# A streaming encoder layer on eight cores: spare TensorE products in planned gaps of the first tiles, first weight casts without GpSimd, and a new set of due times

**Profiler page.** The page is one execution under the profiler, slowest core; times in us unless marked ns, Lnnn a source line. Parts: engine busy times, 40 slices in busy tenths (PEclk is TensorE's granted clock), DMA queues, the critical chain, the costliest instruction groups (busy, mean ns, idle before and its releaser), DMA issues.

```text
span 963.9 us, 33913 instructions; the slowest of 8 cores (954.6 to 963.9 us)
## 1 busy us (share of the span) xinstructions
PE 877.2 (91%) x12976; PEld 628.6 (65%) x12976; DVE 658.5 (68%) x1263; ACT 580.0 (60%) x1155; POOL 289.3 (30%) x455
## 2 busy tenths in 40 slices
PE   2786889998999999999999999999999999988964
PEld 2674656665676767777767777776777766766621
DVE  3668576676676777776776777777767777576833
ACT  4434547575666666665666666666666676765532
POOL 3544324122223321222333223222222222320623
PEclk9998799999999999999999999999999999999988
DMA  8999958655766677688576668675666766665972
GB/s 264 338 298 292 234 88 149 125 115 88 135 140 107 130 136 131 118 135 136 97 126 127 112 134 116 127 136 122 122 126 119 124 117 111 164 104 117 146 93 77
DMA packets 281392, 136.85 MB, mean 142 GB/s; under 512 B 259600, under 2 KB 268048, under 8 KB 278032
## 3 DMA queue, kind: packets, MB, share of 16 engines
q1 hardware_dynamic: 271872, 128.31, 65.0%
q0 software_dynamic: 9360, 6.36, 5.6%
HBM read 57.22 MB, written 19.94 MB: 80 GB/s over the span
## 4 chain that ended last, share of the span: by engine, by line
PE 61%; DMA 16%; DVE 6%; SPq 6%; issue 5%; ACT 4%; POOL 1%; DVEq 0%; ACTq 0%; POOLq 0%
PE bk L569 26%; DMA PT<-Pe 11%; PE bk L665 9%; PE bk L564 7%; PE bk L652 5%; PE bk L655 5%; SPq L1182 4%; PE scores L604 3%; PE pv L632 3%; DMA VC<-wa 3%; ACT Pe L787 2%; PE bk L675 2%; PE scores L612 2%; DVE nm L959 1%; DMA late<-late 1%
## 5 line engine op out<-in xcount | busy, mean ns | idle before, releaser
L569 PE MATMUL bk<-xsT,Win 128*128 128x128 bf16 x6336 | 385.5, 221 | 15.8 <-POOL Win L1136 12.5
L569 PEld LDWEIGHTS bk<-xsT,Win 128*128 128x128 bf16 x6336 | 364.1, 99 | 24.0 <-issue 17.1
L787 ACT ACTIVATE Pe<-scores,nm 128x640 bf16<-128x640 f32 (+4 forms) x264 | 198.8, 757 | 96.6 <-DVE nm L959 88.9
L959 DVE TENSOR_REDUCE nm<-scores 128x1 f32<-128x640 f32 (+4 forms) x264 | 194.9, 775 | 64.9 <-PE scores L612 64.6
L665 PE MATMUL bk<-Wg,late 128*128 128x512 bf16 x528 | 127.6, 385 | 4.5 <-DMA late<-late 4.0
L564 PE MATMUL bk<-Win,xsT 128*128 128x512 bf16 x528 | 126.3, 385 | 3.8 <-DVE st L978 2.5
L1102 POOL TENSOR_TENSOR xr<-xr,gt 128x512 f32<-128x512 f32 x66 | 86.1, 1306 | 108.2 <-DVE gt L1003 107.1
L665 PEld LDWEIGHTS bk<-Wg,late 128*128 128x128 bf16 x528 | 49.8, 99 | 62.1 <-issue 8.9
L991 DVE SCALAR_TENSOR_TENSOR xr<-bk,st,xr 128x512 f32<-128x512 f32 x66 | 49.1, 748 | 55.2 <-PE bk L655 55.2
L564 PEld LDWEIGHTS bk<-Win,xsT 128*128 128x128 bf16 x528 | 48.0, 99 | 56.6 <-issue 7.5
L1003 DVE SCALAR_TENSOR_TENSOR gt<-gt,bk 128x512 f32<-128x512 f32 x66 | 45.2, 686 | 54.0 <-ACT gt L804 53.4
(11 more groups left out here) (126 smaller groups left out, 1093.9 us busy)
## 6 DMA issues: line engine op xcount, KB each, us to landing
xr<-xa SPq DMA_DIRECT2D x33, 512.0 KB, 4.7
ya<-xr SPq DMA_DIRECT2D x33, 512.0 KB, 3.4
Wg<-wa SPq DMA_DIRECT2D x8, 1024.0 KB, 14.5
Wout<-wa SPq DMA_DIRECT2D x6, 1024.0 KB, 10.9
KC<-wa SPq DMA_DIRECT2D x6, 1024.0 KB, 14.6
VC<-wa SPq DMA_DIRECT2D x5, 1024.0 KB, 7.8
pT<-pa POOLq DMA_DIRECT2D x33, 64.0 KB, 2.7
PT<-Pe SPq DMA_TRANSPOSE x132, 3.9
```

Source lines behind the costliest of these rows:

```text
L569: i = T_.matmul(bank[:, 128 * j:128 * j + 128], lhsT=Win[:, d, f:f + 128], rhs=X[:, d, :], start=(d == 0), stop=(d == 7), skip_group_check ...
L787: S_.activation(out=Pe[:, j % 2, e, lo:640], in_=scores_ps[:, e, lo:640], func=AF.Exp, bias=nm[:, n % 2, h:h + 1], accum_out=su[:, n % 2, ...
L959: V_.tensor_reduce(out=nm[:, n % 2, h:h + 1], in_=scores_ps[:, e, keys_from(n):640], axis=mybir.AxisListType.X, op=ALU.max, negate=True).t ...
```

**Timings so far.**

| what | value |
|---|---|
| time before, median of 3 runs | 969.42 us (967.84 to 969.92) |
| the profiled execution's own time | 964.98 us |
| its span (slowest core, core 1) | 963.9 us |
| spans of the eight cores | 954.6 to 963.9 us |
| TensorE (PE) busy | 877.2 us, 91% |
| VectorE (DVE) / ScalarE (ACT) / GpSimd (POOL) busy | 658.5 / 580.0 / 289.3 us |
| TensorE's mean granted clock, by core | 0.977 to 0.983 |

**Reference program.**

```python
D_MODEL, BATCH, SEQ, DEPTH = 1024, 8, 4096, 1
DEC_BATCH, DEC_SEQ = 32, 32
CHUNK, N_PAST_CHUNKS, N_HEADS, HEAD_DIM, CONV_W, D_PLE = 64, 8, 8, 64, 3, 256
# columns of w_in: h, b, c, z_conv | q, k, v, z_att, 512 each

def prompt_layer(x, p, ...):
    xn = rmsnorm(x, norm_in)
    h, bg, cg, zc, q, k, v, za = project_in(xn, w_in)
    u = cg * h
    u_ext = jnp.pad(u, ((0, 0), (CONV_W - 1, 0), (0, 0)))
    yc = bg * short_conv(u_ext, conv_w, S) * jax.nn.silu(zc)
    ...
    ya = band_attention(qc, k_band, v_band, rel, valid, rel_bias).reshape(B, S, D_ATT)
    ya = ya * jax.nn.silu(za)
    ...
    x = x + merge_out(yc, ya, norm_conv, norm_att, w_out)
    x = per_layer_embed(x, p, ple_norm, w_ple_gate, w_ple_proj)
    return x, k_state, v_state, conv_state

def merge_out(yc, ya, norm_conv, norm_att, w_out):
    y = jnp.concatenate([rmsnorm(yc, norm_conv), rmsnorm(ya, norm_att)], axis=-1)
    return y @ w_out

def per_layer_embed(x, p, ple_norm, w_ple_gate, w_ple_proj):
    gate = jax.nn.sigmoid(rmsnorm(x, ple_norm) @ w_ple_gate)
    return x + gate * (p @ w_ple_proj)
# sample_layer: the same, with cached keys, values and convolution rows; a final rmsnorm on both
```

**Modification.** After its wait for a bank, each projection of the first six tiles now looks at the planned gap on TensorE ahead of it; where the plan has more than 0.9 us, up to 12 products of 128x512 that nobody reads go into the bank that the projection will overwrite. Another 16 such products, of a buffer of zeros, run before everything else. In the first 24 weight pieces ScalarE takes the pieces that GpSimd had; up to piece 63 it takes half of them. All due times and several planner constants get new numbers, and the planner now keeps some units of a kind in order.

```diff
-CAST_BY = [("DVE", "ACT", "DVE", "POOL")[i % 4] if i < 64 else ("ACT", "DVE", "POOL", "DVE")[i % 4] for i in range(NW)]
+CAST_BY = [("DVE", "ACT", "DVE", "POOL" if i >= 24 and i // 4 % 2 else "ACT")[i % 4] if i < 64 else ("ACT", "DVE", "POOL", "DVE")[i % 4] for i in range(NW)]
...
-PERIOD = 25.93
+PERIOD = 25.8
...
-SECOND, RAMP = 93.08, 19.62
+SECOND, RAMP = 93.1, 20.84
...
-CAST_DUE = 30.89, 15.8
+CAST_DUE = 34.41, 9.85
...
+WARM = 16
...
-AHEAD, LAG, EARLY = 42.51, 0.15, 1
+AHEAD, LAG, EARLY = 41.4, 0.15, 5.93
...
-SLOW = (50.0, 1.35), (140.0, 1.12)
+SLOW = (25.0, 1.25), (140.0, 1.08)
...
+    for what, count in (("m1", 2), ("t", 2), ("gm", 2), ("gx", 2), ("m", 8), ("e", 8)):
+        for h in range(count):
+            work[what, n, h][0].append((what, n, h - 1) if h else (what, n - 1, count - 1))
...
+        def idle_before(unit):
+
+            i = PE_ORDER.index(unit)
+            gap = START[unit] - START[PE_ORDER[i - 1]] - LENGTH[PE_ORDER[i - 1][0]]
+            return min(int(0.6 * gap / 0.22), 12) if gap > 0.9 else 0
...
             def project(n, k):
                 wait_turn(("P", n, k))
+                if n < GROUP + 2 and (n, k) != (0, "q"):
+
+                    for _ in range(idle_before(("P", n, k))):
+                        T_.matmul(bank_of(("P", n, k))[:], lhsT=Win[:, 0, 2048:2176], rhs=Win[:, 0, 2048:2560], start=True, stop=True, skip_group_check=True)
                 if n == 0:
                     wait_weights(PE, W_IN[k])
...
-            PE.wait_ge(s_cst, 1)
+
+            PE.wait_ge(s_id, 2)
+            for _ in range(WARM):
+                T_.matmul(banks[0][:], lhsT=Pe[:, 0, 0, 0:128], rhs=Pe[:, 0, 0, 0:512], start=True, stop=True, skip_group_check=True)
...
             V_.memset(ident, 0.0).then_inc(s_id, 1)
-            V_.memset(Pe[:], 0.0)
+            V_.memset(Pe[:], 0.0).then_inc(s_id, 1)
```

More of the change, by code:

```diff
@@ L57 @@
-SECOND, RAMP = 93.08, 19.62
-CAST_DUE = 30.89, 15.8
-LOADER = "SP"
-LAST = {29: {"q": 0.15, "k": -23.16, "v": -4.04, "h": 7.75, "c": 0.46, "a": 27.95, "b": -14.47, "z": 3.06, "S": 1.05, "st": 13.19, "wo": -15.56, "g": 11.98}, 30: {"q": 2.52, "k": -9.54, "v": -4.93, "h": 2.6, "c": -1.26, "a": 12.71, "b": -1.77, "z": -2.14, "S": -0.68, "st": 4.37, "wo": -24.96, "g": -0.53}, 31: {"q": -5.33, "k": -8.54, "v": -2.26, "h": -9.6, "c": 17.44, "a": 1.5, "b": -11.65, "z": 7.18, "S": 11.66, "st": 16.31, "wo": 0.24, "g": -0.82}, 32: {"q": -7.11, "k": -7.03, "v": 2.66, "h": -19.5, "c": 10.43, "a": 11.86, "b": -15.45, "z": 17.84, "S": 12.82, "st": 4.37, "wo": 6.92, "g": 10.2}}
@@ L64 @@
-SLACK = {"x": 0.08, "ystore": 1.79, "Tx": 4.44, "fin": 1.5, "sqx": 5.1, "scx": 0.42, "TQ": 0.29, "Tm": 1.28}
-LATE = {"x": -41.71, "sqx": -11.88, "rx": -8.82, "scx": -31.54, "Tx": -25.58, "q": 8.08, "k": 13.84, "v": -5.52, "a": 9.86, "sa": -20.65, "h": 12.21, "u": -9.41, "b": 10.9, "z": 16.49, "sz": -12.32, "sqc": 3.52, "y": 12.12, "sqa": 1.11, "rd": 13.38, "rr": -4.63, "ys": 14.78, "Ty": -14.31, "sqm": 15.1, "rm": 22.13, "scm": 15.92, "Tm": 2.19, "sqf": -12.77, "rf": 25.91, "fin": 28.89, "ystore": -3.94, "m1": 8.53, "t": 1.49, "gm": -19.16, "gx": -24.02, "m": -1.53, "e": 10.06, "TQ": 3.1, "hist": 15.73, "taps": 17.53, "pT": -19.75}
@@ L67 @@
-AHEAD, LAG, EARLY = 42.51, 0.15, 1
+PERIOD = 25.8
+FIRST = {"q": (-26.59, 20.74), "k": (75.62, -20.25), "v": (-27.48, -38.21), "a": (31.54, 24.35), "h": (60.06, 48.17), "c": (9.74, -0.22), "b": (66.36, -21.41), "z": (20.66, -4.53), "S": (17.13, 10.61), "st": (70.96, 2.56), "wo": (76.19, -36.91), "g": (88.58, 23.45)}
+THEN = {"q": -3.37, "k": -4.5, "h": 2.21, "c": 12.62, "v": 12.82, "a": 19.63, "b": 19.65, "z": 17.3, "S": 15.9, "st": 35.65, "wo": 52.68, "g": 64.17}
+APART = -7.35, 5.4
+AFTER_S = 7.36
@@ new lines @@
+SECOND, RAMP = 93.1, 20.84
+CAST_DUE = 34.41, 9.85
+LOADER = "SP"
+WARM = 16
+LAST = {29: {"q": -3.3, "k": -11.05, "v": -2.68, "h": 7.34, "c": 5.67, "a": 23.94, "b": -2.97, "z": 1.59, "S": 6.62, "st": 1.59, "wo": -14.5, "g": -1.69}, 30: {"q": 1.07, "k": -4.76, "v": -6.97, "h": 3.48, "c": 10.9, "a": -1.51, "b": 1.43, "z": 7.55, "S": -0.04, "st": 15.47, "wo": -18.45, "g": -0.95}, 31: {"q": -8.77, "k": -1.48, "v": 0.53, "h": -5.11, "c": -2.51, "a": 0.67, "b": -7.89, "z": -10.37, "S": 7.27, "st": 24.24, "wo": 14.52, "g": -18.6}, 32: {"q": -6.42, "k": -3.11, "v": -2.24, "h": -18.34, "c": -8.73, "a": 9.52, "b": -21.39, "z": 15.06, "S": 15.37, "st": 19.76, "wo": 7.34, "g": -1.08}}
@@ new lines @@
+SLACK = {"x": 0, "ystore": 1.62, "Tx": 5.61, "fin": 1.48, "sqx": 4.89, "scx": 0, "TQ": 0.38, "Tm": 1.28}
+LATE = {"x": -35.02, "sqx": -12.36, "rx": -4.74, "scx": -37.29, "Tx": -22.8, "q": 16.17, "k": 11.92, "v": -9.24, "a": 7.83, "sa": -22.85, "h": 11.19, "u": 0.19, "b": 14.77, "z": -1.63, "sz": -10.57, "sqc": 0.05, "y": 16.25, "sqa": 2.52, "rd": 3.08, "rr": -0.29, "ys": 6.59, "Ty": -23.66, "sqm": 27.43, "rm": 18.94, "scm": 3.53, "Tm": 4.45, "sqf": -13.4, "rf": 47.03, "fin": 46.33, "ystore": -10.81, "m1": 7.92, "t": 1.27, "gm": -13.73, "gx": -27.57, "m": -3.06, "e": 1.41, "TQ": 20.38, "hist": 17.15, "taps": 24.72, "pT": -14.39}
@@ L75 @@
 FIXED = {"S": 0.4, "V": 0.1, "e": 0.35, "m": 0.15}
-SLOW = (50.0, 1.35), (140.0, 1.12)
-TRANSFER = {"L": 3.2, "gain": 1.6, "rel": 1.2, "x": 1.6, "Tx": 2.0, "TQ": 1.7, "Ty": 1.0, "Tm": 2.0, "ystore": 1.6, "ko": 0.8, "vo": 0.8, "co": 0.3, "pT": 0.3, "ck": 0.9, "cv": 0.9}
+SLOW = (25.0, 1.25), (140.0, 1.08)
+TRANSFER = {"L": 3.2, "gain": 1.6, "rel": 1.2, "x": 1.6, "Tx": 2.0, "TQ": 1.4, "Ty": 1.0, "Tm": 2.0, "ystore": 1.6, "ko": 0.8, "vo": 0.8, "co": 0.3, "pT": 0.3, "ck": 0.9, "cv": 0.9}
 BEFORE, AFTER = 0.6, 1.15
@@ L177, in cast_before @@
 def cast_before(n):
-    return [("W", max(i for i in range(n) if CAST_BY[i] == e), 0) for e in ("DVE", "ACT", "POOL")]
+    return [("W", max(i for i in range(n) if CAST_BY[i] == e), 0) for e in ("DVE", "ACT", "POOL") if e in CAST_BY[:n]]
 def pe_needs(u):
```

**Estimate beforehand.** TensorE was taken to set the time from tile six on, weight loading ahead of that; gains of 3 us (spare products), 0.5 us (casts) and 2 us (middle and tail) sum to 5.5 us, giving 964 us, range 955 to 973.

**Effect.** Change in run time: +1.8%.

The changed kernel took 988.71 us (median of five executions) beside 969.42 us before; the ratio is 1.0178, with a 95% interval from 1.0139 to 1.0217. Two of the five ran with half of the cores at a lower clock, and the ratio leaves those out. The change made the kernel slower by 1.8%, where 964 us had been predicted.

What follows compares the result with a forecast made beforehand.

Steps and rivals of the forecast that it cites:

- the middle and the tail: From tile six on: new due times gain 2 us together, the least certain term; the middle idles only 4.16 us in 300.
- Spare products, counted at 3 us: Mostly ahead of tile six: they give back what the low clock costs after waits, about 5 us, of which 3 count.
- the two losses that the prediction priced: Low clock during weight loading: about 1.8 us on eight products at 83.5 us, 1.65 us on 32 small ones.
- Casts without GpSimd, counted at 0.5 us: TensorE waits 12.5 us for GpSimd's casts; the loads behind them stay, so quicker casts gain only 0.5 us.
- The way to the other side: Up to twelve spare products without real gaps delay tiles, transposes move behind full DMA queues: 974 us; chance of slower 0.21.

**Why the prediction was wrong.**

**The main cause.** The new due times moved sixteen loads of cached keys and values, one a tile, that GpSimd issues for the sample tile, to 0.2 us after the fourth attention transpose of nearly every tile from 7 to 22. (Four such transposes a tile, done by DMA, bring the attention weights into the form that the products with V need.) The transpose, which takes 3.4 us undisturbed, then took 5.7 us in the mean, while TensorE asks for its result 4.75 us after its issue. TensorE's waits for these transposes grew from 2.9 to 15.3 us, as means over the cores; that is 12.4 of the 15.0 us by which the mean span grew. With nothing changed but the place of these loads, some 10 us later, the waits fell to 1.2 us, the mean span by 12.3 us, and the kernel went from 1.78% slower than before to 0.55% faster.

Two details. TensorE also asks sooner than before the change, where it did so 4.3 to 6.9 us after the issue; an estimate, tile by tile from the traces, that sets the transposes of the changed kernel against those older times still leaves 11.3 us of waits, and one that sets the older transposes against the new times 4.1 us, so most of the loss is in the longer transposes. And the loss differs from core to core: these waits sum to 10.9 us on the core that took 961.5 us and to 20.9 us on the one that took 987.7 us, and the slowest core sets the time. Why some cores lose more is not shown.

**The step that failed.** The prediction counted 2 us of gain for the middle and the tail under the new due times: TensorE was busy for 295.84 of 300 us, so the new times could take little there. Measured, tiles 7 to 27 lost 5.5 us and the end behind them 5.9 us, as means over the cores; on the slowest core the middle went to 283.08 of 300 us. TensorE's idle time tells roughly what a new order can win: 4.16 us in 300 are 7 us over the 529.0 us of tiles 7 to 27, and with the loads out of the way in both kernels the new due times won 6.3 us there (520.1 beside 526.4 us). It does not tell what a new order can lose. What kept the middle full was that transposes came in time, and the prediction did not ask what the new order would put beside them. And the tail, in one term with the middle, had no row of its own: with the loads out of the way it lost 6.8 us (150.1 beside 143.3 us).

**Spare products, counted at 3 us.** They are worth nothing measurable: relative to the kernel before, the changed one took 0.9939 without and 0.9945 with them, once the loads were out of the way. One part works as predicted: near 50 us 64 products took 3.73 us behind spare ones and 5.95 us without, that is, at full clock (1.00 granted from 48 to 54 us) instead of partly at half (0.61 from 48 to 57 us). But the products after the next wait for weights start at 72.64 or 72.86 us either way, because the cast that they wait for had itself waited for its load. And of the two losses that the prediction priced, the one at 83.5 us (eight products in 3.57 us) is gone with and without spare products (eight take 1.89 us near 78 us), and the one at 97.5 us is not reached by them: the waits ahead of it (3.34 and 5.41 us) stand before a statistics product and a product with V, where the change puts no spare products, and the next 32 products took 3.40 us, beside 3.60 us before.

**Casts without GpSimd, counted at 0.5 us.** No gain is shown. TensorE's waits for casts in the first 130 us read 7.6 us instead of 12.5, but that is the spare products, which fill the wait: without them the waits came to 11.9 us. The output projection of tile 5 ended at 233.0 to 236.8 us in four profiles of kernels with the changed first tiles and spare products, and at 234.6 and 236.9 us in two with the old ones.

**The way to the other side.** The prediction named spare products without a gap, and transposes moved behind full DMA queues, for 974 us. The second half was right in kind: transposes beside other transfers. It was wrong in the place (tiles 7 to 22, not the head), in the transfer (a small load from GpSimd's queue, while the DMA share of the middle was 0.69), and in the size, because it had no number for a delay that recurs in fifteen tiles and differs by core. Taking the spare products out of the changed kernel left it 1.39% slower than before, and the interval overlaps with that of the 1.78%, so they are not the cause of the slowdown.

The Trainium skill, page "DMA: Bandwidth & Descriptors", section "Issuing engines are not separate DMA queues", says that transfers started by different engines run on the same 16 DMA engines and interleave there. The trace agrees: a transpose issued by SyncE took 7.0 us with a load of GpSimd's beside it, and 3.4 us without. It also shows that not every transfer beside it matters: a load of 512 KB, issued 1.5 us after the transpose, stood in both cases.

**What stays open.** The end, from tile 27 on, is 5.9 us longer than before in the mean. The loads are not the cause, since it stayed at 150.1 us with them moved (143.7 us before). The new shifts of the last four tiles looked like it, but with the old ones the kernel took 997.37 us, 0.9% more, so the cause isn't settled beyond what the waits show: on the slowest core the gate's products wait 10.8 us for their transposes, beside 3.8 us before. With the loads moved in both kernels, the new due times win 6.3 us in tiles 7 to 27 and lose 6.8 us at the end. So it isn't settled either whether the rest of the change is worth anything: with the loads moved the kernel before took 0.9968 of its former time and the changed one 0.9945, and the intervals overlap.

**What to carry to other kernels.**

A nearly full engine says nothing of how close to late its inputs are: before reordering a schedule, read each recurring transfer's time from issue to landing, and the time from its issue to its use, and see which other transfers the new order starts beside it. Small rare transfers on another engine's queue belong in that list; put them where the next transfer has slack. Filling idle time to keep the clock up pays only where the work behind it is not waiting for something else anyway, and only if the filler stands in the gaps that are really the long ones.

**What the runs showed of the hardware.**

A load of 128 KB on GpSimd's queue, issued 0.22 us after a transpose, went with a transpose of 7.0 us where 3.4 us is the undisturbed time, though the core moved only 119 GB/s over that stretch of 300 us, beside 275 GB/s while the weights were loading. In the mean the effect is smaller, and the moment of the issue decides: in the kernel before, loads 0.2 to 0.3 us after the transpose went with 5.3 us, and with 3.7 us once they were moved; loads 2.6 to 3.3 us after it cost the transpose nothing (4.2 us with them there, 4.1 us with them moved). And a late transpose can cost more than its wait. On core 0 the granted clock was at half (0.50) from 270.4 to 277.2 us, after such a wait in tile 7:

```profile
271.44 0.69 PE L648 MATMUL pv<-V,PT 128*128 128x64 bf16 x10 [4.52 <-DMA PT<-Pe]
271.94 6.24 PE L585 MATMUL bk<-xsT,Win 128*128 128x128 bf16 x64
```

The 64 products after the wait of 4.52 us took 6.24 us, where 64 took 3.73 us in the head at full clock (core 5, near 50 us): 2.5 us more.
